# Gate products in quarters of the array, bias setup on GpSimd, and a new order of calls in a hybrid decoder step

## The edit

A gate step `s` below 12 (the three blocks of 512 columns) does four matmuls, each with a 64x64 block in its own quarter of the array, in place of two over the whole array with zeros off the diagonal. The second gate then comes out with its halves of 64 partitions exchanged, and ScalarE reads it in two activations. The setup of `cbias` and `nbe` (conv bias, edge corrections) goes from VectorE to GpSimd. The sums along partitions of block 0 come inside the head's last `x_step`. The lists of calls on TensorE, ScalarE and VectorE are put in a new order; `add_squares`, `lam_exp` and `setup_2` are among what moves.

```diff
+QUADS = 12
@@ gpsimd
+            def setup_bias():
+                pool.wait_ge(vec_in, 16)
+                link(CP(cbias[:, :], vec[:, VCW:VCW + LC]))
+                for k in range(1, CONV_W):
+                    link(TT(cbias[:, :], cbias[:, :], vec[:, VCW + k * LC:VCW + (k + 1) * LC], ALU.add))
+                link(TT(cbias[:, :], cbias[:, :], vec[:, VBX:VBX + LC], ALU.mult))
+                link(TT(cbias[:, :], cbias[:, :], vec[:, VCB:VCB + LC], ALU.add))
+                for j in range(SEQ // EDGE):
+                    ins = TS(nbe[:, j], vec[:, VBX:VBX + LC].unsqueeze(2).broadcast_to([P, LC, TAIL]), v(VEDGE + j), None,
+                             ALU.mult)
+                link(ins)
+                TS(nbe[:, :, :, :], nbe[:, :, :, :], -1.0, None, ALU.mult).then_inc(bias_set, 1)
@@ tensor, gates(s)
-                for k in range(2):
-                    mm = MM(GATE[k][:, 0:n], gates_w[:, k, s % LC, :], xc[:, s % XC, 0:n], start=True, stop=True)
+                if s < QUADS:
+                    lo, hi = slice(0, HEAD), slice(HEAD, P)
+                    for k, r, o in ((0, lo, lo), (1, hi, lo), (1, lo, hi), (0, hi, hi)):
+                        mm = MM(GATE[k][o, 0:n], gates_w[r, k, s % LC, r], xc[r, s % XC, 0:n], start=True, stop=True,
+                                skip_group_check=True)
+                else:
+                    for k in range(2):
+                        mm = MM(GATE[k][:, 0:n], gates_w[:, k, s % LC, :], xc[:, s % XC, 0:n], start=True, stop=True)
@@ tensor, the list
             x_step(0, 6)
+            x_step(0, 7, range(0, 2))
             along(0)
-            x_step(0, 7)
+            x_step(0, 7, range(2, LC))
             x_step(1, 0)
...
             x_step(1, 3)
             x_step(1, 4)
-            along(1)
             gates(1)
             x_step(1, 5)
+            along(1)
+            gates(2)
             x_step(1, 6)
-            gates(2)
             x_step(1, 7)
...
@@ scalar, decay(s)
-                A(ii[:, k, 0:n], GATE[1][:, 0:n], ACT.Tanh, bias=lru_c[:, 1, c:c + 1], scale=0.5).then_inc(gates_read, 1)
+                if s < QUADS:
+                    for o, i in ((slice(0, HEAD), slice(HEAD, P)), (slice(HEAD, P), slice(0, HEAD))):
+                        ins = A(ii[o, k, 0:n], GATE[1][i, 0:n], ACT.Tanh, bias=lru_c[o, 1, c:c + 1], scale=0.5)
+                else:
+                    ins = A(ii[:, k, 0:n], GATE[1][:, 0:n], ACT.Tanh, bias=lru_c[:, 1, c:c + 1], scale=0.5)
+                ins.then_inc(gates_read, 1)
@@ vector, z_block(0)
                     dve.wait_ge(zeroed, 3)
+                    dve.wait_ge(bias_set, 1)
@@ vector, the list
             split_wx(0)
-            setup_1()
+            split_wx(1)
             x_tile(1)
-            split_wx(1)
             x_tile(2)
             split_wx(2)
+            split_wx(3)
             x_tile(3)
-            split_wx(3)
-            setup_1b()
+            split_wx(4)
+            setup_1()
+            add_squares(0, 2, 2, 4)
             x_tile(4)
-            split_wx(4)
+            split_wx(5)
             x_tile(5)
...
```

More of the change, by code:

```diff
@@ L370, in build @@
         act_chain = sem("act_chain")
+        pool_chain = sem("pool_chain")
+        bias_set = sem("bias_set")
         def v(i):
@@ L555, in _ @@
             nc.gpsimd.memset(z[:, :, 0:TAIL], 0.0).then_inc(zeroed, 1)
+            link = Chain(pool, pool_chain).link
+            TT = nc.gpsimd.tensor_tensor
+            TS = nc.gpsimd.tensor_scalar
+            CP = nc.gpsimd.tensor_copy
+            def setup_bias():
[10 more added lines that the diff above has]
+                TS(nbe[:, :, :, :], nbe[:, :, :, :], -1.0, None, ALU.mult).then_inc(bias_set, 1)
             def load_rows(k):
@@ L580, in _ @@
             load_ident()
+            setup_bias()
             load_rows(0)
@@ L614, in three, with x_step @@
                 return MM(out, wl, xh, start=False, stop=last)
-            def x_step(b, kt, c_free=None):
+            def x_step(b, kt, cs=range(LC)):
                 if b < NFULL:
@@ L627, in x_step @@
                 xh, xl = xh[:, c0:c0 + n], xl[:, c0:c0 + n]
-                for c in range(LC):
+                for c in cs:
                     if kt == 0 and b > 0:
@@ L638, in x_step @@
                         mm.then_inc(xz_done, 1)
-                if kt < KT - 1 and b < NFULL:
+                if kt < KT - 1 and b < NFULL and cs[-1] == LC - 1:
                     mm.then_inc(x_used, 1)
@@ L830, in _ @@
             x_step(2, 1)
+            x_step(2, 2)
             gates(4)
-            x_step(2, 2)
+            along(3)
             x_step(2, 3)
+            x_step(2, 4)
             gates(5)
-            x_step(2, 4)
-            along(3)
+            x_step(2, 5)
             gates(6)
-            x_step(2, 5)
             x_step(2, 6)
@@ L842, in _ @@
             x_step(3, 0)
+            x_step(3, 1)
             gates(7)
-            x_step(3, 1)
             x_step(3, 2)
@@ L859, in _ @@
             x_step(4, 6)
+            x_step(4, 7)
             gates(10)
-            x_step(4, 7)
             gates(11)
@@ L877, in _ @@
             gates(16)
+            in_unit(6)
             probs_T(0, 1)
-            in_unit(6)
             gates(17)
+            scores(2)
             probs_T(1, 0)
-            scores(2)
             values_T()
-            probs_T(1, 1)
             gates(18)
             in_unit(7)
+            probs_T(1, 1)
             gates(19)
+            scores(3)
             smp_probs_T()
-            scores(3)
-            attend(0)
             smp_attend()
             in_unit(8)
+            in_unit(9)
+            attend(0)
             probs_T(2, 0)
-            in_unit(9)
             probs_T(2, 1)
@@ L900, in _ @@
             out_unit(0, 0, 2)
+            attend(3)
             out_unit(1, 0, 2)
-            attend(3)
             out_unit(2, 0, 2)
@@ L1149, in _ @@
             x_square(1)
-            lam_exp()
             x_tile(2)
+            x_square(2)
             split_wx(2)
-            x_square(2)
+            split_wx(3)
             x_tile(3)
-            split_wx(3)
+            split_wx(4)
             x_square(3)
+            x_square(4)
             x_tile(4)
-            split_wx(4)
+            split_wx(5)
+            x_square(5)
             x_tile(5)
-            split_wx(5)
-            x_square(4)
             x_tile(6)
[L1163 to L1166, removed]
             x_square(6)
             x_square(7)
+            x_tile(7)
+            split_wx(6)
+            split_wx(7)
+            lam_exp()
             x_tile(8)
@@ L1171, in _ @@
             x_tile(10)
+            stds(0)
             x_tile(11)
             x_tile(12)
-            stds(0)
+            rows(0)
             x_tile(13)
-            rows(0)
             keep_along(0)
+            rows(1)
+            rows(2)
             x_tile(14)
-            rows(1)
             x_tile(15)
             x_tile(16)
+            rows(3)
             x_tile(17)
-            rows(2)
-            rows(3)
             stds(1)
+            rows(4)
             decay(0)
             x_tile(18)
-            rows(4)
+            rows(5)
+            x_tile(19)
             decay(1)
-            x_tile(19)
-            rows(5)
+            keep_along(1)
             x_tile(20)
-            x_tile(21)
-            keep_along(1)
             decay(2)
             rows(6)
+            x_tile(21)
+            rows(7)
+            rows(8)
             decay(3)
-            rows(7)
             root(0)
-            rows(8)
             stds(2)
+            x_tile(22)
+            rows(9)
             decay(4)
-            rows(9)
             rows(10)
-            x_tile(22)
+            keep_along(3)
+            rows(11)
             decay(5)
-            keep_along(3)
             x_tile(23)
-            rows(11)
+            rows(12)
             x_tile(24)
-            rows(12)
             stds(3)
@@ L1216, in _ @@
             keep_along(2)
+            x_tile(28)
             decay(6)
-            x_tile(28)
             x_tile(29)
-            decay(7)
             x_tile(30)
             x_tile(31)
+            decay(7)
             root(1)
@@ L1226, in _ @@
             decay(9)
+            z_copy(4)
             decay(10)
-            z_copy(4)
             decay(11)
@@ L1240, in _ @@
             root(3)
+            norms(0)
             in_read_unit(4)
-            norms(0)
             exps(1)
+            decay(16)
             probs_T(0)
             in_read_unit(5)
-            decay(16)
+            smp_exps()
             norms(1)
@@ L1249, in _ @@
             in_read_unit(6)
-            smp_exps()
+            decay(17)
+            probs_T(1)
             gelu_square(0)
-            probs_T(1)
-            decay(17)
-            probs_Tb(1)
             decay(18)
             exps(2)
+            probs_Tb(1)
             in_read_unit(7)
@@ L1259, in _ @@
             gelu_square(1)
```

(169 more changed lines are left out.)

## The computation

```python
def _block_diag(x, w, b):
    B, T = x.shape[:2]
    xr = x.reshape(B, T, LRU_BLOCKS, LRU_BW)      # 8 blocks of 64
    return jnp.einsum('btnd,nde->btne', xr, w).reshape(B, T, LRU_W) + b

def _rg_lru(x, h0, w_a, b_a, w_i, b_i, lam):
    r = jax.nn.sigmoid(_block_diag(x, w_a, b_a))
    ig = jax.nn.sigmoid(_block_diag(x, w_i, b_i))
    log_a = -LRU_C * r * jax.nn.softplus(-lam)
    a = jnp.exp(log_a)
    bterm = jnp.sqrt(-jnp.expm1(2.0 * log_a)) * (ig * x)
    ...                                            # scan: h = a * h + b

def _layer(x, ...):
    z = _rmsnorm(x, g_mix) @ w_in + b_in
    q, k, v, xb, yb = jnp.split(z, ...)
    attn = ...                                     # window 128, sinks, ALiBi
    xc = _causal_conv(xb, conv_prefix, conv_w, conv_b)
    lru = _rg_lru(xc, ...)
    h = x + concat([attn, lru * gelu(yb)]) @ w_out + b_out
    gate, up = jnp.split(_rmsnorm(h, g_ffn) @ w_ffn_in, [D_FF], axis=-1)
    return h + (silu(gate) * up) @ w_ffn_out
```

## Where the time went without the edit

| | us |
|---|---|
| median of 3 runs | 419.42 (419.41 to 419.92) |
| the profiled execution's own time | 417.6 |
| its span (slowest core; cores 413.3 to 415.8) | 415.8 |
| TensorE busy in the span | 401.4 (97%) |
| VectorE busy | 314.8 (76%) |
| ScalarE busy | 261.8 (63%) |
| GpSimd busy | 17.4 (4%) |

### One profiled run, no edit

One profiled execution on the slowest core, in us unless ns is written; L12 is line 12 of the kernel. 1 busy time (PEld: TensorE's weight loads), 2 busy tenths in 40 slices (PEclk: granted clock), 3 DMA queues, 4 the chain that ended last, 5 costly groups with the idle time before them and its releaser, 6 DMA issues.

```text
span 415.8 us, 6959 instructions; the slowest of 8 cores (413.3 to 415.8 us)
## 1 busy us (share of the span) xinstructions
PE 401.4 (97%) x2688; PEld 355.6 (86%) x2688; DVE 314.8 (76%) x605; ACT 261.8 (63%) x451; POOL 17.4 (4%) x39
## 2 busy tenths in 40 slices
PE   7989999999999999989999999999999999999993
PEld 3868777778986877767999999999999999999992
DVE  2897949999999988789997777777777776555503
ACT  4962869988839689999776444544545446444301
POOL 1020111230000002000000000000000000000000
PEclk9989999999999999999999999999999999999997
DMA  7973754461004333229864655655556547664002
GB/s 204 325 241 104 301 162 124 146 229 41 2 1 135 120 101 98 84 71 315 268 213 145 196 169 197 201 172 184 171 187 189 174 157 199 185 188 127 2 0 102
DMA packets 18864, 64.76 MB, mean 156 GB/s; under 512 B 2492, under 2 KB 2780, under 8 KB 18832
## 3 DMA queue, kind: packets, MB, share of 16 engines
q1 hardware_dynamic: 15840, 55.48, 42.5%
q0 software_dynamic: 2704, 8.66, 6.2%
q10 hardware_dynamic: 288, 0.18, 0.2%
HBM read 63.10 MB, written 1.34 MB: 155 GB/s over the span
## 4 chain that ended last, share of the span: by engine, by line
PE 81%; ACT 10%; DVE 4%; DMA 2%; issue 1%; SPq 0%; DVEq 0%; ACTq 0%
PE bank L612 23%; PE bank L613 23%; PE bank L614 23%; PE bank L650 6%; PE bank L696 4%; DMA head<-in_head 2%; ACT s_p L1090 2%; ACT s_p L1097 2%; PE bank L669 1%; DVE xsq L1361 1%; DVE wx_lo L1341 1%; DVE x_lo L1354 1%; ACT L1090 1%; ACT L1062 1%; ACT qq L1044 1%
## 5 line engine op out<-in xcount | busy, mean ns | idle before, releaser
L999 ACT ACTIVATE w_hi<-w_raw 128x1024 fp32r<-128x1024 f32 (+1 forms) x76 | 78.8, 1037 | 86.5 <-PE bank L614 86.5
L1347 DVE TENSOR_TENSOR w_lo<-w_raw,w_hi 128x1024 fp32r<-128x1024 f32 (+1 forms) x76 | 90.5, 1190 | 14.5 <-ACT w_hi L999 14.5
L612 PE MATMUL bank<-u_hi,w_hi 128*128 128x260 f32 x352 | 99.6, 283 | 0.6 <-DVE u_lo L1852 0.6
L613 PE MATMUL bank<-u_lo,w_hi 128*128 128x260 f32 x352 | 99.4, 282 | 0.0
L614 PE MATMUL bank<-u_hi,w_lo 128*128 128x260 f32 x352 | 99.3, 282 | 0.0
L612 PEld LDWEIGHTS bank<-u_hi,w_hi 128*128 128x128 f32 x352 | 66.2, 188 | 1.0 <-DVE u_lo L1852 1.0
L614 PEld LDWEIGHTS bank<-u_hi,w_lo 128*128 128x128 f32 x352 | 66.3, 188 | 0.0
L613 PEld LDWEIGHTS bank<-u_lo,w_hi 128*128 128x128 f32 x352 | 66.1, 188 | 0.0
L612 PE MATMUL bank<-x_hi,wx_hi 128*128 128x512 f32 (+2 forms) x160 | 61.0, 381 | 1.0 <-DVE wx_lo L1341 1.0
L613 PE MATMUL bank<-x_lo,wx_hi 128*128 128x512 f32 (+2 forms) x160 | 56.4, 353 | 0.0
L614 PE MATMUL bank<-x_hi,wx_lo 128*128 128x512 f32 (+2 forms) x160 | 56.2, 351 | 0.0
(11 more groups left out here) (233 smaller groups left out, 665.5 us busy)
## 6 DMA issues: line engine op xcount, KB each, us to landing
w_raw<-in_units SPq DMA_DIRECT2D x70, 512.0 KB, 4.3
w_raw<-in_units SPq DMA_DIRECT2D x16, 448.0 KB, 3.9
xrow<-in_x_tok POOLq DMA_DIRECT2D x12, 512.0 KB, 4.7
head<-in_head SPq DMA_DIRECT2D x8, 512.0 KB, 11.0
xo<-in_xl SPq DMA_DIRECT2D x4, 516.0 KB, 3.9
raw_a<-in_xh SPq DMA_DIRECT2D x4, 512.0 KB, 10.5
raw_b<-in_xh SPq DMA_DIRECT2D x4, 512.0 KB, 9.3
hT<-in_xl POOLq DMA_DIRECT2D x1, 1040.0 KB, 6.2
```

Source lines behind the costliest of these rows:

```text
L612: MM(out, wh, xh, start=first, stop=False)
L613: MM(out, wh, xl, start=False, stop=False)
L999: A(dst[:, 0:m], raw(n)[:, 0:m], ACT.Copy).then_inc(whi_ready, 1)
L1347: TT(dst[:, 0:m], raw(n)[:, 0:m], hi[:, 0:m], ALU.subtract).then_inc(w_ready, 1)
```

## On the chip

Change in run time: +2.0%.

| | before | after |
|---|---|---|
| median | 419.42 us (4 runs, 419.19 to 419.92) | 428.04 us (4 runs; three of them 427.68 to 428.08) |
| ratio (of the three runs) | | 1.0201 (1.0181 to 1.0221) |
| span of the cores | 413.3 to 415.8 us | 418.2 to 425.7 us |
| mean granted TensorE clock of the cores | 0.990 to 0.994 | 0.972 to 0.987 |

The account below looks back on a forecast made before the run. TensorE was taken to set the time, with VectorE nearly as full. Of 8 us off TensorE and up to 2 us off the start, 6 us was expected to reach the end: 413.4 us, range 409.5 to 417.5 us.

Parts of the forecast that it names:

- The quarters on TensorE: Twelve gate steps of 512 columns on TensorE: about 1.05 us each in place of 1.72 us, saving 8 us.
- The second read on ScalarE: Second gate read in two halves of 64 partitions, each likely 0.69 us: 8.3 us more on ScalarE over twelve steps.
- The setup on GpSimd: VectorE loses eight small operations (1.23 us) and some smaller ones: up to 2 us off the start.
- ScalarE has about that much room: Most of ScalarE's extra 8.3 us falls into 60 to 120 us, where it has 8.9 us free.
- can fill the idle time before and behind that stretch: New order of calls can use idle time before and behind 60 to 120 us; no separate size given.
- More than half of the saving reaches the end: Of 8 us off TensorE and up to 2 us off the start, 6 us shortens the whole kernel.
- The strongest way to the other side: Quarters overlap only in pairs, TensorE saves nothing, ScalarE's extra 8.3 us delays gates: about 422 us; slower (over 0.2%): 0.08.

## Looking back

### Why the prediction was wrong

The forecast was 413.4 us (409.5 to 417.5), faster; the kernel took 428.04 us, slower by 2.0%.

- **The quarters on TensorE: right.** A gate step of 512 columns was put at about 1.05 us in place of 1.72 us; the trace shows 1.06 us. Eight records at the 0.43 us that one takes over the whole array would be 3.44 us in a row, so the four tiles came 3.2 times as fast. By the "Measured speedup vs the span model" part of the Trainium skill's page "TensorE: Matmul & The Clock Gate", four tiles packed by rows (K=32, N=512) measured 3.07 times and not four times; this trace, with tiles of 64x64, agrees in kind.
- **The second read on ScalarE: size right.** Forecast 0.69 us for each of twelve steps, 8.3 us in all; measured 683 ns for a read of 64 partitions and 8.2 us more in all.
- **The setup on GpSimd: right in direction.** Up to 2 us off the start were forecast. With the lists of calls in the old order the first gate step came at 41.1 us (median of the cores) in place of 42.1 us; in the change's own order at 41.9 us. Single cores of the kernel before differ by more than that (41.4 to 44.5 us).
- **"ScalarE has about that much room": the step that failed.** The room, 8.9 us between 60 and 120 us, was read from the kernel before and spent on the second reads, as if the new order left it there. The new order spends it too. The prediction gave that order only a gain (it "can fill the idle time before and behind that stretch") and no cost; with whole-array gate steps and one read the new order alone took 421.37 us against 418.21 us. It puts the row-norm calls ahead of x tiles and gate steps that used to come first; each needs a load into one of two buffers (512 KB for twelve of the thirteen; on the slowest core the median load landed 5.8 us after it was issued), and that load is only issued once an earlier row is done. ScalarE worked its list in the order written, so it stopped for 6.7 to 12.4 us in all (0 to 3.1 us before), and the x tiles and gate reads that feed TensorE stood behind it: on the slowest core gate products that were ready at 66.5 us were read at 72.6 us. The row-norm calls' own work between the first gate step and the first projection hardly changed (10.6 us before, 11.4 us after, on the two cores compared); their waits are what came on top.
- **"More than half of the saving reaches the end": wrong too.** With the old order of calls and the quarters the kernel took 417.54 us against 418.21 us, no difference. ScalarE, with the second reads, was now busy 39.0 us of the 40 us from 60 to 100 us on the core looked at, and TensorE 36.2 us. With one read in place of two (leaving out the exchange of halves) four cores took 410.4 us where the kernel before took 415.1 us, 4.7 us less; there VectorE was full, 39.8 us of 40.
- **The strongest way to the other side** was put at 422 us, with quarters that overlap only in pairs. They overlapped nearly four at a time (1.06 us, where four at a time would be 0.86 us). Its second half, that the extra 8.3 us on ScalarE delays the gates, came true: with the old order it took back all of the quarters' gain, and together with the new order more than that.

The main cause of the 8.6 us: the waits of the early row-norm calls and the second reads both take ScalarE's time in the stretch from the first gate step to the first projection, where it had been busy 66.2 us of 82.9 us. Median lengths of that stretch, one profile each; the first row is the kernel before, and "old order" means its lists of calls:

| calls | gate products | reads of gate 2 | stretch, us |
|---|---|---|---|
| old order | whole array | one | 82.9 |
| old order | quarters | two | 82.65 |
| old order | quarters | one | 79.76 (4 cores) |
| new order | whole array | one | 86.0 |
| new order | quarters | one | 82.3 |
| new order | whole array | two | 91.0 (4 cores) |
| new order, row calls put back | quarters | two | 83.8 |
| new order | quarters | two (the change) | 89.1 |

With quarters and the old order the second reads cost 2.9 us, and with one read the new order costs 2.5 us; the two together cost 9.3 us (89.1 against 79.76). The baseline of this sum is known on cores 4 to 7 alone; on these the three are 3.1, 4.0 and 8.7 us, so together they cost more than their sum either way, but by how much is uncertain. The old order with whole-array products and two reads was not run. Whole runs say the same: 1.0201 times the kernel before for the change, 1.0042 with only the row-norm calls put back, 1.0023 with only the second reads gone. The lower clock (0.972 to 0.987 in place of 0.990 to 0.994) is not needed for the loss: with whole-array products, two reads and the new order one core kept a clock of 1.00 in the stretch and needed 88.0 us, against 82.9 us before. The same core of the change needed 88.4 us with shorter gate steps at a clock of 0.97; how much of that is the clock is not shown.

Some of the remainder is in the new list of TensorE, seen in the trace and not run by itself: `gates(11)` directly behind `gates(10)` has to wait for ScalarE's reads of the same two banks. The chain of the change shows it:

```profile
130.55 1.06 PE bank L675 x8
...
131.64 0.69 ACT ra L1071
...
132.35 0.69 ACT ii L1074
...
133.05 0.69 ACT ii L1074
...
133.87 1.09 PE bank L675 x8
```

TensorE stands still for about 2.3 us there, and on all eight cores; before, an `x_step` lay between the two and no wait showed.

The Trainium skill's page "TensorEngine Tiling (Array Packing)", section "PSUM Bottleneck", warns that packing speeds up TensorE and not the reads of the banks. The trace agrees, and more sharply: the products fell by 0.66 us a step and the reads grew by 0.68 us.

### What to carry to other kernels

Spare time of an engine is one budget: when a change takes from it in two places, add both before asking whether the work fits, and count the waits for loads that a new order brings as well as the busy time. A call that needs a load belongs where the load has surely landed, since here everything behind it on ScalarE's list waited with it. Packing matmuls pays only if the reads of their results do not multiply, for here a read of 64 partitions (683 ns) cost as much as one of 128 (687 ns).

### What the runs showed of the hardware that was not expected

After a wait the granted clock could be at its lower level for a while. On the slowest core of the change TensorE stood 3.50 us ahead of the gate step at 78.54 us; that step took 1.98 us and not 1.06 us, and the `x_step` products behind it came every 0.43 us (the pace of 1.2 GHz) until 87.4 us, then every 0.23 us (that of 2.4 GHz):

```profile
85.89 0.43 PE bank L635
...
87.17 0.43 PE bank L635
87.60 0.24 PE bank L636
87.84 0.23 PE bank L637
```

Not every wait did this. After the same wait of 2.30 us ahead of the last gate step in quarters, two of the eight cores took 1.98 us for the step and six took 1.09 us.

The eight small `nbe` operations took 3.7 us on GpSimd (489 ns each in the mean, 303 to 857 ns) against 1.23 us on VectorE. The whole bias setup was done there by 14.0 us, well before `nbe` is first used at 35.9 us.
